# Four drain instructions around column-tiled matmuls left out of a conv and gated-attention block

## The diff under test

The drains before and after the 8 matmuls of `gate_in`, and those before and after the 256 matmuls of the convolution, are left out. These are four places in the text; in the run they are 32 instructions on each core (8 calls of `gate_in`, 8 tiles). Nothing else differs.

```diff
         def gate_in(t):
             hbuf = t % 2
             bi = next_pbank()
-            S.op("pe", lambda e: e.drain())
             for kc in range(8):
                 q = kc % 4
                 S.op("pe", lambda e, bi=bi, kc=kc, q=q: e.matmul(
                     pb[bi][32 * q:32 * q + 32, :], lhsT=wglr[:, kc * 32:kc * 32 + 32], rhs=hT[:, hbuf, kc, :],
                     start=(kc < 4), stop=(kc >= 4), tile_position=(0, 32 * q)),
                     reads=[B["wglr"], B["hT"][hbuf]], writes=[PB[bi]])
-            S.op("pe", lambda e: e.drain())
             S.op("act", lambda e, bi=bi: e.activation(out=glr[:], in_=pb[bi][:], func=AF.Copy),
                  reads=[PB[bi]], writes=[B["glr"]])
...
             wide_tm(t, U_V(1), vT, B["vT"], AF.Copy, True)
-            S.op("pe", lambda e: e.drain())
             for c in range(8):
                 conv_mm(t, c)
-            S.op("pe", lambda e: e.drain())
             handoff(U4ALL, OVER)
```

## The computation

```python
h = rms_norm(x, norm_g)
proj = h @ w_in
(c_val, c_gate, c_z, q, k, v, g_lr, g_r, m_conv, m_gla) = jnp.split(proj, IN_SPLITS, axis=-1)
# conv branch: GLU, causal depthwise conv of 31 taps, LayerNorm, silu, gate, projection
u = c_val * jax.nn.sigmoid(c_gate)
u = causal_depthwise_conv(u, conv_w) + conv_b          # 1024 channels, 31 taps
u = jax.nn.silu(layer_norm(u, ln_g, ln_b)) * jax.nn.silu(c_z)
y_conv = u @ w_conv_out
# attention branch: forget gates of rank 16, 4 heads, chunked recurrence
log_a = jax.nn.log_sigmoid(g_lr @ gate_w2 + gate_b) / 16.0
o = gla_chunked(q, k, v, log_a)
y_gla = (rms_norm(o, gla_norm_g) * jax.nn.silu(g_r)) @ w_gla_out
y = jax.nn.sigmoid(m_conv) * y_conv + jax.nn.sigmoid(m_gla) * y_gla
out = rms_norm(x + y @ w_out, final_g)
```

## Where the time went without the edit

| | |
|---|---|
| time, median of 3 (lowest to highest) | 1552.81 us (1550.95 to 1594.29) |
| profiled execution: time, span of its slowest core | 1549.6 us, 1548.0 us |
| spans of the 8 cores | 1528.4 to 1548.0 us |
| TensorE (PE) busy | 1445.3 us, 93% |
| VectorE, ScalarE, GpSimd busy | 892.9, 633.2, 559.5 us |
| DMA engines, mean share | 78.3% |
| chain that ended last: PE, DMA, VectorE, issue | 74%, 10%, 6%, 3% |

### One profiled run, no edit

How to read it: one execution, slowest core, us unless ns; L and a number is a source line. 1 busy time by engine, 2 the same in 40 slices (tenths; PEclk the granted TensorE clock), 3 DMA queues, 4 the chain that set the end, 5 groups by cost and what they waited for, 6 DMA issues and landing times.

```text
span 1548.0 us, 27951 instructions; the slowest of 8 cores (1528.4 to 1548.0 us)
## 1 busy us (share of the span) xinstructions
PE 1445.3 (93%) x8592; PEld 683.1 (44%) x8592; DVE 892.9 (58%) x1264; ACT 633.2 (41%) x1079; POOL 559.5 (36%) x664
## 2 busy tenths in 40 slices
PE   4668898989999999999999999999999999999997
PEld 2223443444544445444544445444544445444543
DVE  2258645677546665477635675376735676376733
ACT  5224754327643265433524244232634244142621
POOL 2115212425224352255324352253514353352523
PEclk9879999999999999999999999999999999999999
DMA  7998898885978768798794868778695878769571
GB/s 206 283 281 255 268 324 301 254 252 197 305 261 251 243 216 287 264 284 233 192 274 151 224 215 238 188 214 238 179 271 161 209 232 225 215 191 253 160 195 55
DMA packets 223856, 357.75 MB, mean 231 GB/s; under 512 B 68448, under 2 KB 109664, under 8 KB 223712
## 3 DMA queue, kind: packets, MB, share of 16 engines
q1 hardware_dynamic: 223568, 355.83, 78.3%
q0 software_dynamic: 144, 0.13, 0.1%
HBM read 295.19 MB, written 48.76 MB: 222 GB/s over the span
## 4 chain that ended last, share of the span: by engine, by line
PE 74%; DMA 10%; DVE 6%; issue 3%; ACT 2%; SPq 2%; POOL 2%; DVEq 0%; POOLq 0%; ACTq 0%
PE ps_pb L426 35%; PE ps_pb L686 12%; PE ps_pb L436 12%; PE ps_pb L841 7%; DMA sb_stg<-w 4%; DMA usc<-sb_u 4%; PE ps_pb L548 3%; DVE sb_U L554 2%; DVE sb_FP L561 2%; PE ps_pb L749 1%; PE ps_pb L758 1%; PE ps_pb L753 1%; SPq L539 1%; DMA sb_wn<-w_b 1%; DVE sb_wn L369 1%
## 5 line engine op out<-in xcount | busy, mean ns | idle before, releaser
L426 PE MATMUL ps_pb<-sb_hT,sb_wn 128*128 128x512 bf16 x2168 | 494.5, 383 | 14.0 <-DVE sb_wn L369 7.5
L426 PEld LDWEIGHTS ps_pb<-sb_hT,sb_wn 128*128 128x128 bf16 x2168 | 212.3, 99 | 268.0 <-issue 29.6
L686 PE MATMUL ps_pb<-sb_wn,sb_hT 128*128 128x512 bf16 x768 | 182.6, 395 | 29.4 <-ACT sb_wn L372 19.9
L426 PE MATMUL ps_pb<-sb_hT,sb_stg 128*128 128x512 bf16 x904 | 203.4, 379 | 1.6 <-ACT sb_yb L557 1.0
L436 PE MATMUL ps_pb<-sb_big,sb_wn 128*128 128x512 bf16 x728 | 169.4, 382 | 0.0
L985 POOL TENSOR_TENSOR sb_yb<-sb_FP 128x512 bf16<-128x512 f32 x64 | 81.2, 1269 | 178.1 <-DVE sb_FP L982 174.8
L686 PEld LDWEIGHTS ps_pb<-sb_wn,sb_hT 128*128 128x128 bf16 x768 | 76.7, 101 | 131.2 <-issue 49.6
L426 PEld LDWEIGHTS ps_pb<-sb_hT,sb_stg 128*128 128x128 bf16 x904 | 87.6, 98 | 104.6 <-issue 4.1
L563 POOL TENSOR_TENSOR sb_FP<-sb_FP,sb_yb 128x512 f32<-128x512 f32 x56 | 72.4, 1293 | 160.2 <-ACT sb_yb L557 160.2
L715 POOL TENSOR_SCALAR sb_Rbf<-sb_Tst,sb_gar 128x256 bf16<-128x256 f32 x128 | 66.7, 538 | 161.1 <-DVE sb_Tst L764 160.9
L596 POOL TENSOR_TENSOR sb_U<-sb_U,sb_FP 128x512 f32<-128x512 f32 x64 | 97.9, 1557 | 57.2 <-DVE sb_FP L582 57.2
(11 more groups left out here) (118 smaller groups left out, 2027.4 us busy)
## 6 DMA issues: line engine op xcount, KB each, us to landing
sb_wn<-w_b SPq DMA_DIRECT2D x354, 256.0 KB, 4.7
sb_stg<-w SPq DMA_DIRECT2D x152, 512.0 KB, 8.1
sb_stg<-w_b SPq DMA_DIRECT2D x198, 256.0 KB, 4.7
sb_big<-usc SPq DMA_DIRECT2D x256, 135.0 KB, 5.1
w_b<-sb_wn SPq DMA_DIRECT2D x88, 256.0 KB, 7.5
sb_U<-x SPq DMA_DIRECT2D x36, 512.0 KB, 7.7
out<-sb_U SPq DMA_DIRECT2D x32, 512.0 KB, 3.9
sb_xa<-x SPq DMA_DIRECT2D x28, 512.0 KB, 6.1
```

The source lines that it names most:

```text
L426: S.op("pe", lambda e, bi=bi, kc=kc, wap=wap: e.matmul(pb[bi][:], lhsT=wap[:, kc * 128:(kc + 1) * 128], rhs=hT[:, hbuf, kc, :], start=(kc ...
L686: S.op("pe", lambda e, bi=bi, kc=kc, s=s, wap=wap: e.matmul(pb[bi][:], lhsT=hT[:, hbuf, kc, s * 128:(s + 1) * 128], rhs=wap[:, (kc % 2) * ...
```

## Forecast, written ahead of the run

The prediction took TensorE to bound the kernel (busy 93% of the span). Holes of 9.5 us plus 4.2 us of lost overlap gave at most 13.7 us; less a third, 9 us, so 1552.8 - 9 is about 1544 us, range 1537 to 1553 us.

## Timing with the edit

The kernel needs nearly the same time, 0.48% less.

The time without the four drains is 1545.45 us (median of 15 runs, 1539.46 to 1725.08); the kernel before, on the same chip, took 1553.56 us (median of 15, 1549.74 to 1788.79). The ratio is 0.9952 with a 95% interval of 0.9938 to 0.9967: 0.48% faster, or 0.0048 x 1553.56 = 7.5 us, between 5.1 and 9.6 us. Ratios here compare undisturbed runs only, while medians and extremes count all runs.

A forecast was written before the change was run, and what follows sets the result against it.

The forecast's parts named there:

- the idle time ahead of and behind the two places: TensorE holes: 3.9 us before the convolution, 2.5 after, 1.9 before the gate projection, 1.2 at the output projection; 9.5 us.
- the lost overlap of matmuls: At each of 26 holes a drain breaks matmul overlap, about 0.16 us each, an estimate of 4.2 us.
- no outstanding work explains them: Around the convolution: TensorE idle up to 0.67 us before and 0.34 us after, with no outstanding work explaining it.
- took off a third: Over the span: a third of the 13.7 us sum is lost to TensorE's other waits, leaving 9 us.
- weights that come late in the first tiles: First tiles: TensorE waits for weights being cast, so coming earlier only waits longer; no separate size given.
- three waits for the LayerNorm sums in early tiles: Soon after the convolution: TensorE waits for VectorE's sums, 5.4 us in three places; coming earlier only waits longer.
- The other side: At 32 whole-array/32-column passages: say 0.5 us longer than the drain, about 1569 us; 0.02 chance of over 2% slower.

## Looking back

### Why the prediction was right

The forecast was 1544 us, 9 us less, within 1537 to 1553 us; measured were 1545.45 us, and 7.5 us less by the ratio (5.1 to 9.6).

The main cause of the gain is that TensorE's sequencer no longer stops at the drains. Before, it met the drain ahead of the convolution about 4.1 us before the array was empty, stood there, and worked off the semaphore waits of the next matmul (five in the later tiles) only afterwards, about 0.1 us each, with the array idle. With all drains kept but these waits moved ahead of them, the kernel took 0.9969 (0.9949 to 0.9989) of the time before, against 0.9952 for leaving the drains out. The traces give the shares. In tiles 3 to 6 (medians over the cores) the stretches from the last whole-array matmul ahead of each of the two places to the first one behind it took 15.40 us (convolution) and 1.65 us (gate projection), together 17.05 us. With the waits moved they took 14.60 + 1.22 = 15.82 us, and with the drains gone 14.24 + 0.86 = 15.10 us. So 1.23 of 1.95 us, 63%, are the waits, 11 of them in a tile. The other 0.72 us, 0.18 us for each of the four drains, belong to the drains themselves, to emptying the array and starting it again.

Point by point:

- **What the holes are worth.** The prediction added the idle time ahead of and behind the two places, 9.5 us, and the lost overlap of matmuls, 4.2 us, to at most 13.7 us. Over all tiles the stretch of the convolution fell by 8.1 us and that of the gate by 4.9 us (medians over the cores, summed over the tiles), 13.0 us. This step was right, and the second term was needed: the idle time alone would have been too little.
- **Why the holes are there.** The prediction said that no outstanding work explains them. This was wrong: there was work, semaphore waits, in rows of the sequencer that the list of PE's own waits doesn't show. The holes say as much by their size: ahead of the convolution of the first tile PE is idle for 0.22 us, and one wait stands there; in a late tile it is idle for 0.64 us, and five stand there. (0.64 - 0.22) / 4 = 0.105 us a wait. The sum didn't depend on this, but another remedy does: by the stretches above most of the gain can be had with the drains in place.
- **What is lost on the way.** The prediction took off a third, for weights that come late in the first tiles and for the LayerNorm sums. In tiles 3 to 6 the two places give 1.95 us a tile and the whole tile only 1.31 us, so a third is lost there; over the whole run 13.0 us in the places became 7.5 us of time, so four tenths. The size was about right, but partly by luck, for the largest part of the loss is not where the prediction put it. It pointed at three waits for the LayerNorm sums in early tiles, 5.4 us; the sums do cost, but about 0.37 us more in every tile, 3.0 us in all. That loss belongs to one drain alone. VectorE's sums start from the end of the convolution, so a TensorE that goes on sooner behind the convolution only waits longer for them. With just that drain left out the kernel took 1.0000 (0.9982 to 1.0018) of the time before; with just the drain ahead of the convolution left out, which moves the convolution and the sums together, 0.9982 (0.9964 to 1.0001), and the stretch to the sums was unchanged (6.04 us against 6.06 us).
- **The rest of the loss** is in tiles 3 to 6 the 0.26 us a tile by which the stretch from the sums to the gate projection grew (97.43 to 97.69 us, medians). After the change TensorE waits there on some cores for VectorE (from tile 3 on 3.0 us on cores 6 and 7) and on others for transposes by DMA (1.9 us on core 1, 0.8 us on core 5). That the change causes these waits is not shown: with a single drain left out the stretch grew too, by 0.12 and 0.28 us. From the convolution of tile 0 to that of tile 3 the traces of the six kernels give 585.8 to 593.4 us, as far apart as the whole gain, so what the late weights took there stays open.
- **The other side**, that the array pays more when it changes form without having been emptied, did not come. After the change the first 32-column matmul starts 0.31 us after the last whole-array one (1043.75 + 4.48 - 0.38 = 1047.85 us to 1048.16 us; an ordinary step is 0.216 us), which puts the passage at 0.09 us. And 64 drains put where no form changes cost 0.41 us each in tiles 3 to 6, so a drain is dear without any change of form. The Trainium skill, on the page "TensorEngine Tiling (Array Packing)", section "Key Properties", says that a change of tiling mode drains TensorE by itself. The trace does not contradict it, but whatever the array does there costs 0.09 us and not the 0.4 us of a drain instruction.

The rows of one tile show both the passage between the forms and the wait for the LayerNorm sums: PE after the change, core 5 (start, us, operation, [idle before <-releaser]).

```profile
1043.75 4.48 PE L684 MATMUL ps_pb<-sb_stg,sb_hT 128*128 128x512 bf16 x20
1048.16 7.09 PE L548 MATMUL ps_pb<-sb_big,sb_stg 128*32 128x512 bf16 x128
1055.08 7.08 PE L548 MATMUL ps_pb<-sb_big,sb_wn 128*32 128x512 bf16 x128
1062.09 5.35 PE L426 MATMUL ps_pb<-sb_hT,sb_wn 128*128 128x512 bf16 x24
1067.28 0.81 PE L577 MATMUL ps_pb<-sb_HP,sb_onesb 128*128 128x512 bf16 x3
1068.28 0.38 PE L577 MATMUL ps_pb<-sb_HP,sb_onesb 128*128 128x512 bf16 x1 [0.19 <-DVE sb_HP L570]
```

The forms (128\*128 and 128\*32) follow each other without an idle time, and the only one left is the wait for VectorE.

### What to carry to other kernels

Price a drain by what stands behind it: count the semaphore waits of the next instruction (0.107 us each here), add the overlap of two matmuls (0.16 us) and the stop itself (0.11 us), take off what a change of form costs there anyway (0.09 us), and look at the sequencer's rows, since the list of an engine's waits shows the hole but not what fills it. If a drain has to stay, put the waits of the next instruction ahead of it. Then ask whether the next consumer downstream also depends on the stage that ends at the drain; if it does, as the LayerNorm sums did here, the saving becomes a wait.

### What the runs showed of the hardware that was not expected

- In this kernel the sequencer of TensorE runs about 4 us ahead of the array in a dense stretch (the drain's row, 4075 ns), which is some 19 matmuls of 0.216 us. The Trainium skill, "TensorE: Matmul & The Clock Gate", section "Step-by-step: what each phase is for", says that the sequencer takes the next instruction without waiting for the array to finish; the trace agrees, with waits worked off 3.5 us before the matmul that needs them.
- A semaphore wait that has long been fulfilled still takes the sequencer 0.1 us from one to the next (row duration 51 ns). In a dense stretch this is free, behind a drain it is not: in tiles 3 to 7 the array stood empty for 0.107 us at drains with no wait behind them, and for 0.215, 0.321 and 0.639 us with one, two and five.
- A drain with no wait behind it cost 0.27 us between whole-array matmuls (24 matmuls with two such drains took 5.89 us, without any 5.35 us).
- Going from 128-column to 32-column matmuls and back costs about 0.09 us each way without any drain (0.31 us against a step of 0.216 us).
- A releaser named in the trace can be a coincidence: the 0.45 us behind the convolution were put down to ScalarE, and vanished when the drain was left out.
